# Layer 0's gates in four column groups of the array, and the mLSTM's denominators as a 129th column

**Trace summary.** How to read it: one execution, slowest core, us unless ns; L and a number is a source line. 1 busy time by engine, 2 the same in 40 slices (tenths; PEclk the granted TensorE clock), 3 DMA queues, 4 the chain that set the end, 5 groups by cost and what they waited for, 6 DMA issues and landing times.

```text
span 1167.3 us, 13917 instructions
## 1 busy us (share of the span) xinstructions
PE 878.2 (75%) x6212; PEld 453.5 (39%) x6212; DVE 213.0 (18%) x474; ACT 126.9 (11%) x326; POOL 15.1 (1%) x34
## 2 busy tenths in 40 slices
PE   6999998956765665648999988897566666667565
PEld 5868454413221211225667745443222323222312
DVE  3743231100011100000226343201100000000001
ACT  1312010000000000100113332000000000000002
POOL 1000000000000000000000000000000000000000
PEclk9999998989798888788999999998997988897977
DMA  9962689999999999999998327999999999999995
GB/s 361 428 247 96 248 333 428 427 428 427 426 428 428 428 425 430 427 426 429 428 427 338 135 73 288 372 427 427 428 427 427 428 428 426 428 428 428 425 428 247
DMA packets 32991, 441.63 MB, mean 378 GB/s; under 512 B 5024, under 2 KB 5152, under 8 KB 6176
## 3 DMA queue, kind: packets, MB, share of 16 engines
q1 hardware_dynamic: 32624, 440.13, 89.9%
q10 hardware_dynamic: 304, 0.56, 0.1%
HBM read 439.63 MB, written 1.05 MB: 378 GB/s over the span
## 4 chain that ended last, share of the span: by engine, by line
issue 38%; PE 33%; DMA 25%; DVE 2%; ACT 0%; POOL 0%; SPq 0%; POOLq 0%; DVEq 0%
DMA ring<-in_moe_slots 24%; PE bank L801 7%; PE bank L972 4%; PE bank L943 4%; PE bank L896 3%; PE bank L812 2%; PE bank L1024 2%; PE bank L957 2%; PE bank L753 1%; PE bank L929 1%; PE bank L1186 1%; PE bank L1018 1%; PE bank L1142 1%; DMA ring<-in_mixer_slots 1%; PE bank L1160 0%
## 5 line engine op out<-in xcount | busy, mean ns | idle before, releaser
L972 PE MATMUL bank<-ring,arena 128*32 128x512 f32 x2016 | 299.8, 731 | 167.6 <-DMA ring<-in_moe_slots 155.8
L972 PEld LDWEIGHTS bank<-ring,arena 128*32 128x32 f32 x2016 | 62.9, 122 | 363.2 <-DMA ring<-in_moe_slots 216.0
L943 PE MATMUL bank<-ring,arena 128*32 128x256 f32 x1280 | 82.8, 406 | 26.3 <-DMA ring<-in_moe_slots 20.8
L801 PE MATMUL bank<-hx,ring 128*128 128x256 f32 x384 | 85.0, 380 | 0.0
L1839 DVE TENSOR_TENSOR arena<-bank,cols 128x512 f32<-128x512 f32 x32 | 22.1, 692 | 342.5 <-PE bank L929 342.4
L801 PEld LDWEIGHTS bank<-hx,ring 128*128 128x128 f32 x384 | 72.3, 190 | 10.2 <-issue 0.8
L929 PEld LDWEIGHTS bank<-arena,xs 128*128 128x128 f32 x512 | 61.8, 198 | 32.4 <-issue 32.0
L957 PE MATMUL bank<-arena 128*128 128x256 f32 x256 | 71.0, 408 | 0.0
L929 PE MATMUL bank<-arena,xs 128*128 128x128 f32 x512 | 67.5, 287 | 1.8 <-DVE arena L1852 1.2
L1352 ACT ACTIVATE arena<-bank 128x512 f32<-128x512 f32 x16 | 9.6, 598 | 525.6 <-PE bank L972 525.6
L943 PE MATMUL bank<-ring,hx 128*32 128x256 f32 x640 | 45.9, 437 | 26.5 <-DMA ring<-in_moe_slots 25.1
(11 more groups left out here) (248 smaller groups left out, 566.2 us busy)
## 6 DMA issues: line engine op xcount, KB each, us to landing
ring<-in_moe_slots SPq DMA_DIRECT2D x186, 2048.0 KB, 40.6
ring<-in_mixer_slots SPq DMA_DIRECT2D x15, 2048.0 KB, 22.3
arena<-in_moe_slots SPq DMA_DIRECT2D x4, 2048.0 KB, 10.0
hx<-in_moe_slots SPq DMA_DIRECT2D x2, 2048.0 KB, 7.7
ring<-in_mixer_slots SPq DMA_DIRECT2D x2, 1024.0 KB, 8.6
xs<-in_x_turned SPq DMA_DIRECT2D x2, 512.0 KB, 4.5
hx<-in_x SPq DMA_DIRECT2D x2, 512.0 KB, 8.0
out<-xs SPq DMA_DIRECT2D x2, 512.0 KB, 3.1
```

The lines of the kernel that those rows point to most:

```text
L801: ins = pe.matmul(bank_of(name)[:, c * S:(c + 1) * S], w[:, k, n:n + P], xT[:, k, :], start=(k == 0), stop=(k == KT - 1))
L943: ins = pe.matmul(y[e * CAP:(e + 1) * CAP, 0:QUARTER], turned[:, f, e * CAP:(e + 1) * CAP], w[:, e, f, :], start=(f == 0), stop=(f == FT - ...
L972: ins = pe.matmul(hy[half][e * CAP:(e + 1) * CAP, :], xg[buf][:, n, e * CAP:(e + 1) * CAP], slot_e(step)[:, e, half * HALF:(half + 1) * HALF],
```

**Timings so far.**

| What | Before |
|---|---|
| median of 3 runs (lowest, highest) | 1171.94 us (1171.12, 1172.63) |
| profiled execution: its time / its span | 1169.06 us / 1167.3 us |
| busy in the span: TensorE, VectorE, ScalarE | 75%, 18%, 11% |
| mean rate of the transfers over the span | 378 GB/s |
| DMA share, 70 to 112 us and 112 to 160 us | 0.29 and 0.62 |
| DMA share, 160 to 250 us and 250 to 520 us | 1.01 and 1.01 |
| VectorE busy between 114.68 and 128.52 us | 5.83 us |
| TensorE's granted clock, 0 to 160 us | 1.00 of full speed |

**Computes.**

```python
proj = xn @ w_in                      # xn is the RMS-normed input, 256 x 1024
xa, ga, q, k, v, o, ip, fp = jnp.split(proj, idx, axis=-1)   # ip, fp: 4 columns each
hb = mlstm_chunkwise(q, k, v, ip + mb_i, fp + mb_f)
...
# within mlstm_chunkwise, for each of 4 heads of width 128
s = jnp.einsum('bhld,bhsd->bhls', q_, k_) * w_intra
num = (w_inter[..., None] * jnp.einsum('bhld,bhde->bhle', q_, C)
       + jnp.einsum('bhls,bhse->bhle', s, v_))
den = w_inter * jnp.einsum('bhld,bhd->bhl', q_, n) + jnp.sum(s, axis=-1)
h = num / jnp.maximum(jnp.abs(den), jnp.exp(-m_t))[..., None]
```

**Change tried.** The gates' weights are padded to 32 columns (8 real ones, 24 zeros). Product k goes to column group k mod 4 of the array, and two products are summed in each group, so that four partial sums stand in the bank at partitions 0, 32, 64 and 96. ScalarE copies them to SBUF, and one product with a matrix of zeros and ones (`gate_sums`, 128 x 36, built by VectorE from the identity) adds the four parts, behind q0's products. The gate weights' transfer waits until VectorE has zeroed the padding. `v_n` gets a 129th column of ones per head; the numerators' products take 129 columns and lie in four banks, two heads in each, and the six instructions per head for the denominators go. VectorE then copies the denominators from four banks in place of one and forms `yb` in four pieces in place of two.

```diff
@@ tensor engine
-            wait_free(pe, "gates")
+            wait_free(pe, "gparts")
             pe.wait_ge(xT_ready, 1)
             for k in range(KT):
-                for g in range(2):
-                    ins = pe.matmul(bank_of("gates")[32 * g:32 * g + MH, 0:S], w_gate[:, k, g * MH:(g + 1) * MH],
-                                    xT[:, k, :], start=(k == 0), stop=(k == KT - 1), skip_group_check=True)
-            full(ins, "gates")
-            project_T(1, ["q0", "q1"])
+                g = k % 4
+                ins = pe.matmul(bank_of("gparts")[32 * g:32 * g + 32, 0:S], w_gate[:, k, :], xT[:, k, :],
+                                start=(k < 4), stop=(k >= 4), skip_group_check=True)
+            full(ins, "gparts")
+            project_T(1, ["q0"])
+            wait_free(pe, "gates")
+            wait_read(pe, "gparts")
+            pe.wait_ge(sums_ready, 1)
+            full(pe.matmul(bank_of("gates")[0:36, 0:S], gate_sums, gate_parts, start=True, stop=True), "gates")
+            project_T(1, ["q1"], 1)
...
             def head_values(hd):
                 pe.wait_ge(p_ready, hd + 1)
                 pb = pbuf[:, hd % 2, :]
-                vh = slice(hd * P, (hd + 1) * P)
-                pe.matmul(num_ps[0][:, vh], pb[:, 0:P], v_n[:, 0, vh], start=True, stop=True)
-                pe.matmul(num_ps[1][:, vh], pb[:, P:2 * P], v_n[:, 0, vh], start=True, stop=False)
-                pe.matmul(num_ps[1][:, vh], pb[:, 2 * P:3 * P], v_n[:, 1, vh], start=False, stop=True)
-                pe.matmul(den_ps[:, hd:hd + 1], pb[:, 0:P], ones[:, 0:1], start=True, stop=True)
-                pe.matmul(den_ps[:, MH + hd:MH + hd + 1], pb[:, P:2 * P], ones[:, 0:1], start=True, stop=False)
-                pe.matmul(den_ps[:, MH + hd:MH + hd + 1], pb[:, 2 * P:3 * P], ones[:, 0:1], start=False,
+                pe.matmul(num_ps[hd // 2][:, hd % 2, :], pb[:, 0:P], v_n[:, 0, hd, :], start=True, stop=True)
+                pe.matmul(num_ps[2 + hd // 2][:, hd % 2, :], pb[:, P:2 * P], v_n[:, 0, hd, :], start=True, stop=False)
+                pe.matmul(num_ps[2 + hd // 2][:, hd % 2, :], pb[:, 2 * P:3 * P], v_n[:, 1, hd, :], start=False,
                           stop=True).then_inc(num_done, 1)
@@ scalar engine
-            act.dma_start(w_gate[:, :, :], gate_weights)\
+            act.wait_ge(gate_zeroed, 1)
+            act.dma_start(w_gate[:, :, 0:2 * MH], gate_weights)\
                 .then_inc(gates_loaded, 16)
...
+            def copy_gates():
+                wait_full(act, "gparts")
+                free(act.activation(gate_parts, bank_of("gparts")[:, 0:S], ACT.Copy), "gparts")
...
             step_done()
+            copy_gates()
             copy_fill(pair(qT, 0), "q0")
@@ vector engine
+            dve.memset(w_gate[:, :, 2 * MH:], 0.0).then_inc(gate_zeroed, 1)
             dve.memset(xpad[:, :, 0:TAPS - 1], 0.0)
+            dve.memset(v_n[:, :, :, P:P + 1], 1.0)
+            dve.memset(gate_sums, 0.0).then_inc(gate_zeroed, 1)
...
+            dve.wait_ge(ident_ready, 1)
+            dve.wait_ge(gate_zeroed, 2)
+            same = ident[:, :].rearrange("p (g j) -> p j g", g=4)
+            dve.tensor_reduce(gate_sums[:, 0:MH], same[:, 0:MH, :], AX.X, ALU.add)
+            dve.tensor_reduce(gate_sums[:, 32:32 + MH], same[:, MH:2 * MH, :], AX.X, ALU.add).then_inc(sums_ready, 1)
             norm_mean(0)
...
-            link(dve.tensor_copy(den, den_ps[:, 0:8]))
+            for n, bank in enumerate(num_ps):
+                ins = dve.tensor_copy(den[:, 2 * n:2 * n + 2].unsqueeze(2), bank[:, :, P:P + 1])
+            link(ins)
```

More of the change, by code:

```diff
@@ L203 @@
 FILLS = (
-    ["xa0", "xa1", "gates", "q0", "q1"]
+    ["xa0", "xa1", "gparts", "q0", "gates", "q1"]
     + [f"lru{j}" for j in range(WT)] + ["k0", "k1", "v0", "v1", "cols_am", "mmax0", "sc0", "ga0", "mmax1", "sc1", "ga1",
@@ L262, in build @@
         top8_no = sb("top8_no", [P, TT, 8], U32)
-        w_gate = sb("w_gate", [P, KT, 2 * MH])
         w_route = sb("w_route", [P, LAYERS, KT, NG + NE])
@@ L289, in build @@
         xc_f, r_f, i_f, t1_f, ga_f = flat
-        qT, kT, v_t, so = (view(6160 + 1024 * n, WT, S) for n in range(4))
-        v_n = view(6160 + 2048, TT, W)
+        qT, kT = (view(6160 + 1024 * n, WT, S) for n in range(2))
+        v_n = view(6160 + 2048, TT, MH, P + 1)
+        so = view(9240, WT, S)
+        w_gate = view(5136, KT, 32)
+        gate_parts = view(5392, S)
+        gate_sums = view(5648, 36)
         yb = view(6160, TT, MH, P)
         sq = view(7184, TT, MH, P)
-        lrow = view(10256, 256)
+        lrow = view(10264, 256)
         wbuf = r_f[:, 0:2 * (S + P)].rearrange("p (b w) -> p b w", b=2)
@@ L365, in build @@
         root_ps = psum[4]
-        den_ps = psum[5]
-        num_ps = psum[6:8]
+        num_ps = [bank[:, 0:2 * (P + 1)].rearrange("p (h e) -> p h e", h=2) for bank in psum[4:8]]
         o_ps = psum[4:8]
@@ L378, in build @@
         half_loaded = sem("half_loaded")
+        sums_ready = sem("sums_ready")
+        gate_zeroed = sem("gate_zeroed")
         blocks_zeroed = sem("blocks_zeroed")
@@ L1311, in _ @@
             for t in range(TT):
-                copy_fill(v_n[:, t, :], f"v{t}")
+                wait_full(act, f"v{t}")
+                free(act.activation(v_n[:, t, :, 0:P], bank_of(f"v{t}")[:, :].rearrange("p (h e) -> p h e", h=MH),
+                                    ACT.Copy), f"v{t}")
             step_done()
@@ L1565, in _ @@
                 .then_inc(lam_abs, 1)
+            dve.wait_ge(ident_ready, 1)
[3 more added lines that the diff above has]
+            dve.tensor_reduce(gate_sums[:, 32:32 + MH], same[:, MH:2 * MH, :], AX.X, ALU.add).then_inc(sums_ready, 1)
             norm_mean(0)
-            dve.wait_ge(ident_ready, 1)
             diagonal()
@@ L1703, in _ @@
             link(dve.reciprocal(den, den2))
-            for t in range(TT):
-                ins = dve.tensor_tensor(yb[:, t, :, :], num_ps[t][:, :].rearrange("p (h e) -> p h e", h=MH),
-                                        den[:, t * MH:(t + 1) * MH].unsqueeze(2).broadcast_to([P, MH, P]), ALU.mult)
+            for n, bank in enumerate(num_ps):
+                ins = dve.tensor_tensor(yb[:, n // 2, n % 2 * 2:n % 2 * 2 + 2, :], bank[:, :, 0:P],
+                                        den[:, 2 * n:2 * n + 2].unsqueeze(2).broadcast_to([P, 2, P]), ALU.mult)
             link(ins)
```

**Forecast.** The prediction took TensorE to bound the kernel where the change acts. Gates 2.2 us plus denominators 2.2 us less 1.0 us for smaller weight pieces gave 3.4 us saved: 1168.5 us, range 1166.0 to 1171.0.

**After the run.** New time over old: 0.9972, so close to no change.

| What | Before | After |
|---|---|---|
| median of 10 runs (lowest, highest) | 1171.09 us (1169.80, 1172.76) | 1168.30 us (1165.87, 1169.56) |
| profiled execution: its time / its span | 1169.06 / 1167.3 us | 1168.51 / 1166.8 us |
| TensorE busy, instructions | 878.2 us, 6212 | 872.5 us, 6174 |
| DMA share, 70 to 112 us and 112 to 160 us | 0.29 and 0.62 | 0.33 and 0.68 |

The ratio of the runs is 0.9972, 95% interval 0.9963 to 0.9980: 3.3 us faster by the ratio (2.3 to 4.3 us), 2.8 us by the medians. The two profiled executions differ by only 0.5 us; why is shown further down.

The account below looks back on a forecast made before the run.

Parts of the forecast that it names:

- TensorE bounds the mixer, and the transfers do not: Layer 0's mixer: TensorE's chain has no gap from 26 to 61 us; transfers use 0.29 of their share from 70 to 112 us.
- Gates: 3.55 us to 0.9 + 0.4 us, 2.2 us saved: Gate products: 16 instructions in four groups take 0.9 us, the product adding the parts 0.4 us, against 3.55 us.
- Denominators: 2.2 us saved: Mixer's denominators: 0.12 + 0.22 + 0.22 us for each of four heads go; the 129th column costs hundredths of a microsecond.
- VectorE's small copies cost nothing: VectorE's added small copies lie before 128.5 us, where it is busy only 5.83 of 13.84 us.
- 1.0 us for gate weights in 32-byte pieces: Kernel start: 900 more packets at 18 ns over 16 engines cost 1.0 us, competing with the first half slot that starts TensorE.

**Why the prediction was mostly right, and where a term missed.**

**The main cause.** Layer 0's mixer is one unbroken chain of TensorE products, and the change takes 4.46 us out of it (98.64 against 103.10 us from the end of the raw products to VectorE's step on the turned yb). The kernel went from 1171.09 to 1168.30 us. With 4.3 us of useless products put back into the mixer and everything else of the change kept, it took 1171.64 us, against 1170.97 us for the kernel before in the same runs: ratio 1.0002 (0.9991 to 1.0013). TensorE's time there is the gain.

**TensorE bounds the mixer, and the transfers do not.** Right. Between two kernels with useless products in the mixer, one with sixty instructions of 0.216 us (13.0 us) more than the other, the difference at the end was 12.9 us. The transfer that opens layer 0's experts was issued 4.3 us earlier (151.97 against 156.31 us), and the DMA share between 112 and 160 us rose from 0.62 to 0.68.

**Gates: 3.55 us to 0.9 + 0.4 us, 2.2 us saved.** Nearly right: 1.00 + 0.55 us. The rate in four groups was taken from the expert products of the same shape, corrected for their low clock (56 ns), and came out at 62 ns. With the gates alone changed the mixer was 1.81 us shorter, since q's two halves took 0.2 us more than together. The Trainium skill, TensorEngine Tiling (Array Packing), section Theoretical Speedup, gives up to 4x where the small dimension is at most 32. The trace comes near it: 216 / 62 = 3.5 times the rate of the projections' instructions of 128 columns.

**Denominators: 2.2 us saved.** Right as far as it went: the six instructions per head took 0.56 us and are gone, and a product with 129 columns takes 0.22 us like one with 128. Left out were the products behind each head, 0.10 us shorter each of four times. With the denominators alone changed the mixer was 2.69 us shorter.

**VectorE's small copies cost nothing.** Right: yb was formed 8.2 us after the last numerator (110.44 to 118.63 us) in place of 7.9 us (114.68 to 122.55 us), and TensorE came to it at 124.17 us.

**The step that failed: 1.0 us for gate weights in 32-byte pieces.** The prediction let the first weights land 1.0 us later, for some 900 more packets at 18 ns each. That price came from packets of 256 bytes for the most part and from a share rounded to 0.4%. ScalarE's DMA queue in the first 12 us, before and after (packets, MB, share of 16 engines):

```profile
q10 hardware_dynamic: 160, 0.03, 1.3%
```

```profile
q10 hardware_dynamic: 1056, 0.03, 5.0%
```

The difference is 7.1 us for 896 packets, 7.9 ns each, 0.4 us over 16 engines. The first weights landed 0.2 us later after the change than before it. Over the profiles of all eight kernels, the landing lay between 9.23 and 9.43 us with 1,056 packets and between 8.88 and 9.05 us with 160. So the term was 0.2 to 0.5 us, and with the mixer's 4.5 us the sum should have been 4.0 to 4.3 us.

**What the sum left out: the clock.** The forecast of 3.4 us stood closer to the measured gain (2.8 us by the medians, 3.3 us by the ratio) than its right form of 4.0 to 4.3 us would have, which is luck and not insight. In layer 1's attention TensorE idles twice for 2 to 3 us, and behind each stretch the granted clock sits near its half level for 4 to 8 us, longer in the trace of the changed kernel than in that of the kernel before. With both stretches filled by useless products the kernel before took 1165.64 in place of 1171.65 us, and the changed one 1162.26 us, at a clock of 1.00 there. So some 6 us of either kernel are clock by the medians. In the two profiled executions it cost 3.1 us before and 5.7 us after. That, and 0.8 us lost behind the last wait for a transfer in layer 0's experts, is why their spans differ by 0.5 us only.

**What stays open.** The medians differ by 2.8 us (3.3 us by the ratio, 2.3 to 4.3 us by its interval), the filled kernels by 3.4 us, the mixer by 4.5 us. Of the gap, 0.7 to 0.8 us went in layer 0's experts in both traced pairs, filled and unfilled. For the rest the clock in layer 1's attention is a candidate and not a shown cause, as each kernel was traced once. Whether the change itself lengthens the low clock there isn't settled, and the traces don't rule it out: from layer 1's mixer weights to its transfer into hx, the two unfilled kernels with the old gates took 153.44 and 153.48 us, and the four with the new gates 155.99 to 156.29 us. Nor do the parts add up at the end: the gates alone gained 2.2 us by the ratio (0.9981), the denominators alone 3.7 us (0.9968), the whole 3.3 us (0.9972), with about one microsecond either way on each, though their savings in the mixer add up (1.81 + 2.69 us against 4.46 us).

**What to carry to other kernels.**

Where TensorE's chain has no gap and the transfers wait for it, count its instructions: here 13.0 us added to the chain came out as 12.9 us at the end, and 4.5 us removed as 2.3 to 4.3 us. The useless-product test (give the saved time back, see the gain vanish) shows that the gain is TensorE's time. A product of one column costs nearly as much as one of 128 (0.19 against 0.22 us) when each brings its own weights, so here a column of ones in the neighbouring operand cost nothing that the trace shows (0.22 us with 128 and with 129 columns). Compare stages and not spans when a gain is as small as what the clock costs in another stage, and look for idle stretches of TensorE ahead of its long products: here filling two of them gave more than the change (6.0 against 2.8 us).

**What the runs showed of the hardware that was not expected.**

- Useless products in two idle stretches (2.8 and 2.1 us) made the kernel 6.0 us faster (1165.64 against 1171.65 us). The longest product group behind the second stretch took 9.57 us in the changed kernel, at a clock of 0.57, and 7.11 us filled. The chain of waits, changed kernel, then the same filled:

```profile
702.49 9.57 PE bank L1191 x16
```

```profile
698.67 7.11 PE bank L1194 x16
```

- The clock is still at 1.00 in the idle stretch itself and falls when TensorE is at work again (0.57 from 680 to 684 us before, 1.00 from 676 to 680 us). The Trainium skill, TensorE: Matmul & The Clock Gate, section What's actually happening, calls the low clock the default state, which activity lifts. The traces agree in part: with the stretches filled the rows read 1.00 throughout, but they read 1.00 in the idle stretches themselves as well.
- Two more places differ from trace to trace. At the start the first 32 products took 8.56 to 9.85 us in the profiles of the eight kernels, where the next 32 took 6.91 us; the granted clock reads 1.00 there, and the cause isn't shown. Behind the last wait for a transfer in layer 0's experts the next 32 instructions took 2.90 to 3.64 us, where the same group takes 1.86 us at full clock; the granted clock reads 0.50 from 532 to 536 us in the changed kernel.
- The two halves of q take 7.10 us each with the small product between them, and 14.01 us together without it. Small packets of 32 bytes cost 7.9 ns of an engine each (896 more packets, 7.1 us), half of what the 160 packets of the kernel before did (2.5 us, 16 ns each).
